# Moving the head-norm, score and softmax steps of a transformer block to later slots of its schedule

### What is the reference?

```python
h = rms_norm(x, norm_mix)
rq, rk, rv, rg, fq, fk, fv, ff, mq, g_ret, g_fox, g_mem = split(h @ w_in)

# retention: 4 heads of 256, causal, with a decay per head
ro = retention(rotary(rq), rotary(rk), rv)       # (q k^T * decay) v
ro = head_rms(ro) * silu(rg)
y_ret = ro @ w_o_ret

# forgetting attention: 16 heads of 64
y_fox = fox(rms_norm(fq), rms_norm(fk), fv, log_sigmoid(ff)) @ w_o_fox

# memory attention: 4 heads of 256 into 256 memory tokens
mk, mv = split(rms_norm(mem, norm_mem) @ w_mem_kv)
p = softmax(rms_norm(mq) @ rms_norm(mk)^T / 16)
y_mem = (p @ mv) @ w_o_mem

merged = sigmoid(g_ret)*y_ret + sigmoid(g_fox)*y_fox + sigmoid(g_mem)*y_mem
x = x + merged @ w_out
x = x + grouped_moe(rms_norm(x, norm_ffn))       # 16 experts, top 2 of one group
```

### What does the change do?

Only slot numbers change. No operation is added or taken away. In retention the scores and values go one slot later, the head norm three, ret_out two; rotary stays. The squares of the memory (mem_sq) start three slots later and stand on every second slot instead of on every one. The norms of the memory keys and queries go one slot later, and the transposes and values of the memory softmax one slot later for the first three of four heads.

```diff
--- before.py
+++ after.py
@@ -108,31 +108,31 @@
         put(b + 9, "rotary", 2 * h)
         put(b + 17, "rotary", 2 * h + 1)
         for j in range(TT):
-            put(b + 23 + 2 * j, "ret_score", TT * h + j)
+            put(b + 24 + 2 * j, "ret_score", TT * h + j)
         for e in range(HEAD_TILES):
-            put(b + 31 + 2 * e, "ret_pv", HEAD_TILES * h + e)
-        put(b + 35, "norm", 16 + h)
-        put(b + 41, "ret_out", h)
+            put(b + 32 + 2 * e, "ret_pv", HEAD_TILES * h + e)
+        put(b + 38, "norm", 16 + h)
+        put(b + 43, "ret_out", h)
 
     base = 4 * FIRST["o_ret"]
     for k in range(KT):
-        put(base + 5 + k, "mem_sq", k)
-    put(base + 13, "mem_norm", 0)
+        put(base + 8 + 2 * k, "mem_sq", k)
+    put(base + 24, "mem_norm", 0)
     for k in range(KT):
         put(4 * FIRST["g_mem"] + 1 + k, "mem_split", k)
     base = 4 * FIRST["mk"]
     for h in range(MEM_HEADS):
-        put(base + 8 * h + 10, "norm", 20 + h)
+        put(base + 8 * h + 11, "norm", 20 + h)
     base = 4 * FIRST["mq"]
     for h in range(MEM_HEADS):
         b = base + 8 * h
-        put(b + 9, "norm", 24 + h)
+        put(b + 10, "norm", 24 + h)
         for j in range(TT):
             put(b + 18 + j, "mem_score", TT * h + j)
             put(b + 19 + j, "mem_scale", TT * h + j)
-            put(b + 20 + j, "mem_turn", TT * h + j)
+            put(b + 20 + j + (h < MEM_HEADS - 1), "mem_turn", TT * h + j)
         for e in range(HEAD_TILES):
-            put(b + 25 + e, "mem_pv", HEAD_TILES * h + e)
+            put(b + 25 + e + (h < MEM_HEADS - 1), "mem_pv", HEAD_TILES * h + e)
 
     base = 4 * (FIRST["out"] + 4)
     for tt in range(TT):
```

### Where does the old version spend its time?

How to read it: one execution, slowest core, us unless ns; L and a number is a source line. 1 busy time by engine, 2 the same in 40 slices (tenths; PEclk the granted TensorE clock), 3 DMA queues, 4 the chain that set the end, 5 groups by cost and what they waited for, 6 DMA issues and landing times.

```text
span 1341.8 us, 16595 instructions
## 1 busy us (share of the span) xinstructions
PE 1233.0 (92%) x5549; PEld 960.9 (72%) x5549; DVE 758.9 (57%) x1074; ACT 667.0 (50%) x1006; POOL 320.5 (24%) x274
## 2 busy tenths in 40 slices
PE   5998999999999999899999899999985999999995
PEld 3865666566878767677878887668774788788884
DVE  4343456443232545645345555435537899999994
ACT  4245556556212323433443644552244788788882
POOL 0024535430000314523200525300001222222221
PEclk8997899889999999999999999999995999999998
DMA  4321011101223322122322451112447899999991
GB/s 166 110 79 48 32 34 46 48 32 48 96 93 101 111 71 79 55 71 79 126 79 95 142 157 63 47 48 95 151 144 271 299 395 397 390 391 393 397 398 36
DMA packets 59529, 198.31 MB, mean 148 GB/s; under 512 B 10646, under 2 KB 11542, under 8 KB 59344
## 3 DMA queue, kind: packets, MB, share of 16 engines
q1 hardware_dynamic: 51648, 182.95, 38.0%
q0 software_dynamic: 7680, 14.41, 3.0%
q10 hardware_dynamic: 144, 0.20, 0.0%
HBM read 198.33 MB, written 12.58 MB: 157 GB/s over the span
## 4 chain that ended last, share of the span: by engine, by line
PE 71%; issue 8%; DVE 7%; ACT 6%; DMA 5%; POOL 2%; DVEq 0%; POOLq 0%; ACTq 0%
PE ps L554 34%; PE ps L766 13%; PE ps L547 10%; ACT work L819 3%; DMA work<-out_x,out_i 3%; DMA out_x<-work,out_i 2%; PE ps L668 1%; PE ps L679 1%; PE ps L648 1%; PE ps L562 1%; ACT w_split L819 1%; PE ps L716 1%; PE ps L635 1%; PE ps L743 1%; PE ps L536 1%
## 5 line engine op out<-in xcount | busy, mean ns | idle before, releaser
L554 PE MATMUL ps<-h_split,w_split 128*128 128x512 f32 x1752 | 451.9, 410 | 3.3 <-DVE big L1186 2.9
L554 PEld LDWEIGHTS ps<-h_split,w_split 128*128 128x128 f32 x1752 | 330.2, 192 | 94.4 <-issue 28.4
L1133 DVE TENSOR_TENSOR w_split<-big,w_split 128x1024 fp32r<-128x1024 f32 x137 | 189.1, 1384 | 204.6 <-ACT w_split L819 204.0
L766 PE MATMUL ps<-h_split,o_split 128*128 128x512 f32 x1152 | 276.8, 398 | 6.2 <-DVE h_split L1473 3.1
L819 ACT ACTIVATE h_split<-big 128x1024 fp32r<-128x1024 f32 (+1 forms) x200 | 208.5, 1046 | 96.8 <-PE ps L766 50.1
L766 PEld LDWEIGHTS ps<-h_split,o_split 128*128 128x128 f32 x1152 | 217.0, 191 | 53.5 <-DVE h_split L1473 6.0
L1473 DVE TENSOR_TENSOR h_split<-big,h_split 128x1024 fp32r<-128x1024 f32 x192 | 224.4, 1218 | 7.5 <-ACT h_split L819 5.1
L819 ACT ACTIVATE w_split<-big 128x1024 fp32r<-128x1024 f32 x137 | 144.1, 1053 | 134.3 <-PE ps L547 68.0
L554 PE MATMUL ps<-o_split,w_split 128*128 128x512 f32 (+1 forms) x768 | 156.7, 363 | 1.1 <-DVE work L1200 0.9
L554 PEld LDWEIGHTS ps<-o_split,w_split 128*128 128x128 f32 x768 | 131.0, 189 | 23.8 <-issue 1.8
L819 ACT ACTIVATE work<-ps 128x512 f32<-128x512 f32 (+1 forms) x120 | 65.9, 550 | 143.4 <-PE ps L554 52.9
(11 more groups left out here) (192 smaller groups left out, 1158.9 us busy)
## 6 DMA issues: line engine op xcount, KB each, us to landing
big<-in_experts SPq DMA_DIRECT2D x192, 512.0 KB, 6.1
big<-in_w SPq DMA_DIRECT2D x137, 512.0 KB, 3.3
big<-in_xT SPq DMA_DIRECT2D x4, 512.0 KB, 6.6
big<-in_x SPq DMA_DIRECT2D x1, 2048.0 KB, 7.8
out_x<-big SPq DMA_DIRECT2D x4, 512.0 KB, 4.0
h<-big SPq DMA_DIRECT2D x4, 512.0 KB, 6.7
work<-in_decay POOLq DMA_DIRECT2D x4, 256.0 KB, 3.0
big<-in_memT SPq DMA_DIRECT2D x1, 1024.0 KB, 5.6
```

The costliest lines, as they stand in the source:

```text
L554: last = mm(out, w[:, k * P:(k + 1) * P], x[:, a, k, :], start=(k == 0 and n == 0), stop=(k == KT - 1 and n == 2))
L766: last = mm(ps[:, first_bank + half, :], x[:, a, kk, :], w[:, half * 512:(half + 1) * 512], start=(kk == 0 and n == 0), stop=(kk == depth ...
L1133: nc.vector.tensor_tensor(w_split[:, 1, c % SPLIT, :], raw[:, c % RAW, :], f(w_split[:, 0, c % SPLIT, :]), ALU.subtract).then_inc(lo_ready, 1)
```

### How fast was the old version?

| | us |
|---|---|
| median of 3 runs | 1341.38 (1339.78 to 1345.7) |
| the profiled execution | 1343.62 |
| its span in the trace | 1341.8 |
| TensorE matmul busy | 1233.0 (92%) |
| VectorE busy | 758.9 (57%) |
| ScalarE busy | 667.0 (50%) |
| GpSimd busy | 320.5 (24%) |

### What did the forecast say?

TensorE was taken to bound the mixing part, with only its short waits changeable. Terms +5 + 2 + 2.3 - 3.5 - 1 = about +5 on 1341.4 us; predicted 1345.5 us, between 1336 and 1352.

### What happened to the run time?

New time over old: 1.0055, so slower.

The kernel after takes 1351.15 us (median of 20 runs, 1344.77 to 1354.24), the kernel before in the same series 1343.57 us (1337.2 to 1347.32). The ratio is 1.0055, 95% interval [1.004, 1.007]: 7.6 us slower. The executions profiled lie further apart than the medians: 1353.76 us with a span of 1351.9 after, 1343.62 us with a span of 1341.8 before.

What follows compares the result with a forecast made beforehand.

Steps and rivals of the forecast that it cites:

- a class that had been given a chance of 0.27: Whole kernel: slower by over 0.5%; within 0.5% had 0.58 and faster by over 0.5% had 0.15.
- the waits in retention and behind it at +7: Retention: +5 us over the three transitions between heads, and +2 us behind the last head.
- The wait at the norm goes, and one for a PSUM bank comes: Retention transitions: norm wait of 2.95 us goes; a bank wait of about 6.8 us appears and covers the score's 2.15.
- Each transition between heads costs the new wait less the two old ones: Retention: 6.8 - 5.1 = +1.7 us per transition between heads, three times, +5 us.
- Behind the last head a new wait of about 2 us: Behind retention's last head, gate chunks wait for the same ScalarE: estimated +2 us.
- The squares of the memory (mem_sq) wait four times instead of twice: Memory: a mem_sq on a chunk's first slot waits 1.36 us; four hits instead of two, +2.3 us over 3.1.
- The transposes of the memory softmax wait 3.5 us less: Memory softmax: transposes (5.8 us of waits) lose one slot of wait for three of four heads, -3.5 us.
- The norms of the memory's keys and queries wait 1 us less: Memory branch: key and query norms save about another 1 us of TensorE wait.
- The strongest way to the other side: Retention: VectorE no longer overlaps GpSimd's refinement, silu chain shortens, bank wait at most 3.5 us; time about 1335 us.

Runs made afterwards that it cites:

- the first experiments: Against the kernel before (1341.8 us): retention part alone 1352.72 us, memory part alone 1341.73; against the kernel after: norm at slot 36 1339.27, matmuls in the wait 1342.13.

### Why was the prediction right, and where it was not?

The prediction was 1345.5 us within 1336 to 1352, "slightly slower" by 5 us, most likely within half a per cent. Measured were 1351.15 us against 1343.57, a ratio of 1.0055 [1.004, 1.007]: the direction was right, the median lies in the range, near its upper end, and the size is a little above the half per cent, in a class that had been given a chance of 0.27. The terms add up to 1346.2 us, not to 1345.5.

The main cause of the loss is the low clock of TensorE behind a wait that the later head norm made. Before the change TensorE waited 2.95 us at a retention head's norm and 2.13 us at the next head's first score, and the granted clock stayed at 1.00. After it TensorE waits 6.03 us in one piece, and its matmuls run at a granted clock of 0.50 (1.2 GHz) for some 5 us: six matmuls take 2.90 us instead of 1.4. With 24 useless matmuls placed in each of the three waits, and nothing else altered, the clock stayed at 1.00 and the kernel took 1342.13 us, 1.0001 [0.9979, 1.0022] times the kernel before. In the traces the part of the kernel from the projection rv to the output projection takes 554.6 us before, 565.4 after and 557.3 with the waits filled: 8.1 of 10.8 us are the clock. The Trainium skill, in "TensorE: Matmul & The Clock Gate" (Part 1: The HAM clock gate), says that the throttled state is the default, that activity releases it and that TensorE falls back to 1.2 GHz when it idles. The traces agree: 0.50 behind 6.03 us of idleness, 1.00 with the same stretch filled.

That the sum came near is in part luck. It had no term for the clock, which cost 8.1 us, and it set the waits in retention and behind it at +7 where they gave +4.

Point by point:

- **The wait at the norm goes, and one for a PSUM bank comes.** Right. The norm starts a chain: ScalarE's seed, GpSimd's refinement of it, the gated output (ret_out), then silu(rg) over the same buffer, whose read frees the PSUM bank that TensorE needs next. The bank was free 18.2 us behind the norm's end, where 19.2 were taken over from the kernel before, and the wait was 6.03 us and not 6.8. When silu(rg) was written to another buffer and put ahead of ret_out, the wait for the bank vanished and 5.03 us appeared one quarter later, at the next head's first score, for GpSimd's rotary. The chain has two ends that lie close together.
- **Each transition between heads costs the new wait less the two old ones, 6.8 - 5.1 = +1.7 us.** This is the step that failed. As a difference of waits it was +0.95 us (6.03 for 2.95 + 2.13). As a price of the transition it was +3.65 us (51.66 us from one to the next, 48.01 before). A wait was taken to cost its own length, and one wait of 6 us to cost the same as two of 3 and 2 with work between them. Moving nothing but the norm shows it plainest: the wait was 5.19 us for the former 5.08 together, and the kernel took 1346.64 us against 1340.86, a ratio of 1.0036 [1.0013, 1.0059].
- **Behind the last head a new wait of about 2 us.** It was 1.21 us, at the full clock.
- **The squares of the memory (mem_sq) wait four times instead of twice, +2.3 us.** Measured +3.5: 1.71 and three times 1.62 us for 0.35 and two times 1.36. The rule was right, that a square on the first slot of a chunk waits for VectorE's merge and split. The single wait got longer because on consecutive slots a square of the slot before had stood between the chunk's end and that quarter; with every second slot it doesn't, and TensorE arrives 0.27 us earlier at the same block of VectorE.
- **The transposes of the memory softmax wait 3.5 us less.** Measured 5.8 to 2.6 us, -3.2.
- **The norms of the memory's keys and queries wait 1 us less.** Missed: with the key norms a slot later the waits only moved to the banks and the copies, 0.84 + 1.58 + 1.70 + 0.83 = 5.0 us for 3.6. GpSimd's refinement, 8.0 us from one key norm to the next, sets the pace there. The memory part of the change alone came to a ratio of 0.9995 [0.9972, 1.0018], nothing.
- **The strongest way to the other side**, a chain so much shorter that the bank wait is no more than 3.5 us, did not come: it was 1 us shorter. That a short wait would have helped is shown by the whole change with the head norm one slot later instead of three: wait 3.37 us, ratio 0.998 [0.9961, 1.0], 10 us below the ratio of the change.

The 2.7 us that are not clock are less than the waits give: +0.95 three times, +1.2 behind the last head, +3.5 and +1.4 against -3.2 in the memory branch make +5.8, less 0.3 for a short wait at 461 us that is gone. 1.5 us of the difference is that the profiled execution of before had a slow stretch in the memory softmax itself (granted clock 0.76 and 0.62 from 825.6 to 831 us) that the others did not have: between the same two transposes it took 847.82 - 825.66 = 22.2 us, with the retention part alone 20.6. The remaining 1.3 us I cannot assign; fewer interruptions of the matmul stream are a guess.

Left open: what an execution that isn't profiled loses. The 20 runs of the kernel after fall into two groups: four with a mean granted clock of 0.963 or 0.964 took 1344.8 to 1346.0 us, sixteen with 0.956 to 0.960 took 1349.2 to 1354.2 us. This need not come from retention, since the kernel before, unchanged, has two groups too: of the 31 runs beside the first experiments fourteen with 0.958 to 0.961 took 1343.3 to 1347.7 us, the other seventeen 1337.8 to 1342.3. And the traces differ by as much ahead of everything that was moved: TensorE came to the projection rv after 386.7 and 387.0 us in two of them (granted clock 0.96) and after 391.6 to 394.0 us in the others (0.94 or 0.95). How much of the 7.6 us between the medians, against 10.1 between the profiled pair, is such a start and how much is retention, no run here separates.

### What carries over to other kernels?

When a step of a static schedule is moved, follow the whole chain that starts at it to the next place where TensorE needs its end: the three slots that removed a wait of 2.95 us also put off everything behind the norm. And price a wait of TensorE by its length and by what it does to the clock: two waits of 3 and 2 us with work between them were cheaper than one of 5 us by some 2 us, and than one of 6 us by some 3.5 us, each time. If a wait can't be shortened, look first whether some work, even a quarter of another chunk, can stand in its middle.

### What was not expected of the hardware?

- Equal waits had unequal prices. Behind three waits of 3.37 us in one kernel (the change with the head norm one slot later instead of three) the first six matmuls took 2.90, 1.89 and 1.86 us, and the granted clock had fallen in one case before and in the others after their start. Waits of 2.95 us in the kernel before showed no fall.
- The clock fell once behind a wait of only 1.91 us in the kernel before, in the memory softmax, where the stretch from 822.5 to 825.6 us had 1.25 us of matmuls. Here it was 1.00 over the stretch, then:

```profile
822.50:825.60 3.10, 1.25 (x6) 1.00 0.11 28
825.60:828.00 2.40, 2.34 (x11) 0.76 0.46 183
828.00:831.00 3.00, 3.00 (x12) 0.62 0.00 0
```

With only the retention part of the change the same code waited 1.90 us there, behind as few matmuls, and the clock stayed at 1.00:

```profile
832.15:835.25 3.10, 1.26 (x6) 1.00 0.12 21
835.25:837.65 2.40, 2.34 (x13) 1.00 0.49 191
837.65:840.65 3.00, 3.00 (x16) 1.00 0.00 0
```

- VectorE and GpSimd hold each other up strongly. The kernel before's timeline has the same subtraction alone and beside GpSimd's rotary: 1.23 us and 3.51 us.

```profile
492.40 1.29 POOL L1584 TENSOR_TENSOR work<-work 128x512 f32<-128x512 f32 x1
492.50 3.51 DVE L1133 TENSOR_TENSOR w_split<-big,w_split 128x1024 fp32r<-128x1024 f32 x1 [0.74 <-ACT w_split L819]
493.63 1.28 POOL L1585 TENSOR_TENSOR work<-work 128x512 f32<-128x512 f32 x1
...
494.99 2.16 POOL L1586 TENSOR_TENSOR work<-work 128x512 f32<-128x512 f32 x1
...
660.55 1.23 DVE L1133 TENSOR_TENSOR w_split<-big,w_split 128x1024 fp32r<-128x1024 f32 x1 [1.74 <-ACT w_split L819]
```

In the kernel that writes silu(rg) to another buffer two such subtractions beside the rotary stretched two of its operations to 2.25 and 2.24 us, and the last, behind them, took 1.26. The Trainium skill, in "SBUF — State Buffer", says that VectorE and GpSimd share one port pair under an exclusive lock, so that one of them blocks while the other's instruction runs. These rows agree with that.
